# Hybrid attention and retention layer on 8 cores: panel products, key rotations, weight splits and exponentials become separate steps of one new order, and ScalarE evicts the own tiles

## The edit

- Products, rotations, splits and exponentials are steps of their own, written out in `schedule()`: `ka` is the product alone and `kE` the rotation on VectorE and GpSimd; `hi` and `lo` are the two halves of a split; `E0` and `E1` are the exponentials of the two maps.
- In a head with keys still to make, `S` is followed on TensorE by the queries and the keys of two heads later, and the rotation of those keys stands behind `W` and `T`. The splits of a key panel are made in the head before the one that multiplies it. Low parts of even and odd `ka` panels from panel 2 on go to VectorE and no longer to GpSimd.
- The rotations have two buffers each for the shuffled keys and queries.
- The first `va` product and its splits, the first own tiles and the first rotations change places; the own tiles are spread otherwise.
- `kr` is cut into `krA` and `krB`, and the scores of a retention head stand behind the first half of the next head's keys.
- ScalarE evicts all own tiles and the retention queries, as plain copies; GpSimd scales the gates by the norm afterwards, two at a time (`zs`).
- The 8 transposes of the new retention values and the 8 state updates are grouped; a panel takes the slot that is free first, and the other transfers stand between the loads by step.

Cut to its core (`kt` before is the first two heads' rotation; the methods that only change their grouping are left out):

```diff
-SPLIT_KINDS = ("ka", "va", "kr", "X")
-LEAD = 6
...
-    s = [("k01", 0), ("norm", 0), *take(4), ("bc", 0), ("kt", 0), *take(1), ("qa", 0), ("kt", 1), ("qa", 1),
-         ("sv", 0), *take(1), ("sw", 0), ("va", 0)]
-    for h in range(DH):
-        more = h + 2 < DH
-        s += [("S", h)] + take(1)
-        if h % 2 == 0:
-            s += ([("ka", h + 2)] if more else take(2)) + [("W", h)] + take(1) + [("T", h)]
-            s += ([("qa", h + 2)] if more else take(1)) + ([("sv", h // 2 + 1)] if more else []) + [("O", h)]
+    hi = lambda kind, *i: [("hi", (kind, j)) for j in i]
+    lo = lambda kind, *i: [("lo", (kind, j)) for j in i]
+    s = [("k01", 0), ("norm", 0), *take(1), *hi("va", 0, 1), *take(1), ("sv", 0), *lo("va", 0, 1), ("bc", 0), *take(2),
+         ("kE", 0), ("kE", 1), ("qa", 0), ("qa", 1), *hi("ka", 2), *lo("ka", 2), ("va", 0), ("sw", 0)]
+    for p in range(DH // 2):
+        h, g = 2 * p, 2 * p + 1
+        if g + 2 < DH:
+            s += [("S", h), ("E0", h), ("qa", h + 2), ("E1", h), *hi("ka", g + 2), ("ka", h + 2), ("W", h), *lo("ka", g + 2),
+                  ("T", h), ("kE", h + 2), *take(1), ("O", h), ("sv", p + 1), *hi("va", g + 1, g + 2)]
+            s += [("S", g), ("E0", g), ("qa", g + 2), ("E1", g), ("sw", p + 1), ("ka", g + 2), ("W", g), *lo("va", g + 1, g + 2),
+                  ("T", g), ("kE", g + 2), *take(1), ("O", g), *(hi("ka", g + 3) + lo("ka", g + 3) if g + 3 < DH else []),
+                  ("va", p + 1)]
         else:
-            if more:
-                s += [("ka", h + 2), ("W", h), ("sw", h // 2 + 1), ("T", h), ("qa", h + 2), ("O", h), ("va", h // 2 + 1)]
-            else:
-                s += take(2) + [("W", h)] + take(1) + [("T", h)] + take(1) + [("O", h), ("ret_tables", 0)]
+            s += [("S", h), *take(1), ("E0", h), *take(1), ("E1", h), *take(2), ("W", h), *take(1), ("T", h), *take(1), ("O", h)]
+            s += [("S", g), *take(1), ("E0", g), *take(1), ("E1", g), *take(1), *hi("kr", 0), *take(1), ("W", g), *lo("kr", 0),
+                  *hi("kr", 1), *take(1), ("T", g), *lo("kr", 1), *take(1), ("O", g), ("ret_tables", 0)]
     for i in range(RH):
-        s += [("kr", i)] + ([("oN", 0)] if i == 1 else []) + [("qr", i), *take(2 if i < 3 else 0), ("sc", i)]
+        after = [("kr", 2 * i + 2), ("kr", 2 * i + 3)] if i + 1 < RH else [("X", 0), ("X", 1)]
+        split = [*hi(after[0][0], after[0][1]), *lo(after[0][0], after[0][1]), *hi(after[1][0], after[1][1]), *lo(after[1][0], after[1][1])]
+        s += [("krA", i)]
+        if i == 0:
+            s += [("krE", 0), ("qr", 0), *split, ("krB", 0), *take(3), ("sc", 0), *take(1)]
+        else:
+            s += ([("sc", i - 1)] if i > 1 else [("oN", 0)]) + [("krE", i), ("qr", i), *split, ("krB", i)]
+    s += [*take(3), ("sc", RH - 1)]
     s += list(own)
-    s += [("pages", 0), ("gates", 0), ("X", 0), ("sig", 0), ("aT", 0), ("X", 1), ("sig", 1), ("X", 2), ("sig", 2)]
-    for d in range(3, 7):
-        s += [("saK", 2 * (d - 3)), ("X", d), ("saK", 2 * (d - 3) + 1), ("sig", d)] + ([("saS", 0)] if d == 4 else [])
-    s += [("X", 7), ("sig", 7), ("saS", 1), ("vr", 0), ("saW", 0), ("vT", 0), ("vr", 1), ("vr", 2), ("saT", 0), ("vr", 3),
-          ("saO", 0), ("rV", 0), ("rG", 0)]
+    s += [("pages", 0), ("aT", 0), *hi("X", 2)]
+    for d in range(KD):
+        s += [("X", d)] + ([*lo("X", d + 2)] if d + 2 < KD else []) + ([*hi("X", d + 3)] if d + 3 < KD else [])
+        s += [("zs", d), ("sig", d)]
+        if 3 <= d < 7:
+            s += ([("saS", 0)] if d == 5 else []) + [("saK", 2 * (d - 3)), ("saK", 2 * (d - 3) + 1)]
+    s += [("saS", 1), ("vr", 0), ("saW", 0), ("vT", 0), ("vr", 1), ("vr", 2), ("saT", 0), ("vr", 3),
+          ("saO", 0), ("rG", 0)]
     for h in range(1, RH):
-        s += [("vr", VE * h + e) for e in range(VE)] + [("rV", h), ("rG", h)] + ([("rK", 0), ("saX", 0)] if h == 1 else [])
-    s += [("pa", 0), ("pa", 1), ("rN", 0), ("pa", 2), ("rsO", 0), ("pa", 3), ("pa", 4), ("rB", 0), ("pa", 5), ("rsX", 0)]
+        s += [("vr", VE * h + e) for e in range(VE)] + [("rG", h)] + ([("rK", 0), ("saX", 0)] if h == 1 else [])
+    s += [("pa", 0), ("rV", 0), ("pa", 1), ("rN", 0), ("pa", 2), ("rsO", 0), ("pa", 3), ("pa", 4), ("rB", 0), ("pa", 5), ("rsX", 0)]
     s += [("rM", h) for h in range(RH)] + [("pa", 6), ("pa", 7)]
     for f in range(KD):
-        s += [("pb", f), ("rsS", f)]
+        s += [("pb", f)] + ([("rsS", f // 2 - 1)] if f in (2, 4) else [])
     s += [("wo", f) for f in range(KD)]
...
+def last_step(n):
+
+    kind, i = SOURCE[n]
+    if kind == "ka" and i < 2:
+        return AT["k01", 0]
+    if kind == "kr":
+        return AT["krA" if i % 2 == 0 else "krB", i // 2]
+    if kind in ("va", "qr", "pb", "gu"):
+        return AT[kind, i // 2]
+    if kind == "down":
+        return AT[kind, min(KD - 1, (KD * (i + 1) - 1) // NP_GU)]
+    if kind in ("gr", "gate"):
+        return AT["own", i if kind == "gr" else i + GA]
+    return AT[kind, i]
 def slot_table():
 
     slot, before, uses, last = [], [], [0] * (SLOTS + EXTRA), {}
-    ring = list(range(SLOTS))
     turn = []
+    free_at = [-1] * SLOTS
     for n in range(N_PANELS):
+        kind, i = SOURCE[n]
         if n == FIRST["vr", 8]:
-            ring = list(range(SLOTS, SLOTS + EXTRA)) + ring
-        s = ring.pop(0)
-        ring.append(s)
+            free_at += [AT["X", KD - 1]] * EXTRA
+        if kind == "va" and i % 2:
+            s = slot[-1] + 1
+        elif kind == "va":
+            s = min(range(SLOTS - 1), key=lambda s: (max(free_at[s:s + 2]), s))
+        else:
+            s = min(range(len(free_at)), key=lambda s: (free_at[s], s))
         slot.append(s)
         before.append(last.get(s))
         last[s] = n
+        free_at[s] = last_step(n)
         uses[s] += 1
         turn.append(uses[s])
     return slot, before, turn
 
 
 SLOT, BEFORE, TURN = slot_table()
-SPLIT = [n for n in range(N_PANELS) if SOURCE[n][0] in SPLIT_KINDS]
+SPLIT = [PANEL["ka", 0], PANEL["ka", 1]] + [PANEL[i] for kind, i in SCHEDULE if kind == "hi"]
 HOW = {n: m for m, n in enumerate(SPLIT)}
 
 
 def split_table():
 
-    high, low, by, count = {}, {}, {}, {"dve": 0, "pool": 0}
-    order = {}
-    for m, n in enumerate(SPLIT):
+    by, count, number = {}, {"dve": 0, "pool": 0}, {}
+    for n in [PANEL["ka", 0], PANEL["ka", 1]] + [PANEL[i] for kind, i in SCHEDULE if kind == "lo"]:
         kind, i = SOURCE[n]
-        at = max(0, USED_AT[n] - LEAD)
-        if m >= H_SLOTS:
-            at = max(at, USED_AT[SPLIT[m - H_SLOTS]] + 1)
-        if m:
-            at = max(at, high[SPLIT[m - 1]])
-        high[n] = at
-        low[n] = max(at, AT["sv", i // 2] + 1) if kind == "va" else at
-        if m:
-            low[n] = max(low[n], low[SPLIT[m - 1]])
-        by[n] = "pool" if (kind, i) == ("ka", 1) or kind == "ka" and i > 1 or kind in ("va", "kr", "X") and i % 2 else "dve"
+        by[n] = "pool" if low_on_pool(kind, i) else "dve"
         count[by[n]] += 1
-        order[n] = count[by[n]]
-    return high, low, by, order
-
-
-HIGH_AT, LOW_AT, LOW_BY, LOW_NO = split_table()
+        number[n] = count[by[n]]
+    return by, number
+
+
+def low_on_pool(kind, i):
+    return (kind, i) == ("ka", 1) or kind in ("va", "kr", "X") and i % 2 == 1
+
+
+LOW_BY, LOW_NO = split_table()
+
+
+def own_on_act(i):
+    return True
...
+    swaps = [swap[:, :], zg[:, N_OWN - 8:N_OWN, :].rearrange("p f n -> p (f n)")[:, 0:T]]
+    q_swaps = [q_swap[:, :], zg[:, N_OWN - 9, :]]
...
-        def splits(at_):
-            for n in SPLIT:
-                if HIGH_AT[n] == at_:
-                    act_high_panel(act, n)
+        def high_part(key):
+            act_high_panel(act, PANEL[key])
+
+        def own(i):
+            if not own_on_act(i):
+                return
+            key = ("own", i)
+            single_is_full(act, key)
+            nc.scalar.copy(zg[:, i, :], single(key)[:, 0:NO]).then_inc(free_single(key), 1)
+
+        def qr(i):
+            if i == 0:
+                act.wait_ge(rstd_ready, 2)
+            else:
+                act.wait_ge(rq_ready, i)
+            for ab in range(2):
+                key = ("qr", i, ab)
+                single_is_full(act, key)
+                nc.scalar.copy(rq_raw[:, ab, :], single(key)[:, 0:NO]).then_inc(free_single(key), 1)
 
         def first_keys(_):
...
-        def exps(h):
-            for c in range(2):
-                act.wait_ge(max_ready, 2 * h + c + 1)
-                nc.scalar.activation(s_sb[:, c, :], s_sb[:, c, :], ACT.Exp, bias=neg_max[:, c:c + 1],
-                                     accum_out=sums[:, c:c + 1]).then_inc(exp_done, 1)
+        def exps(h, c):
+            act.wait_ge(max_ready, 2 * h + c + 1)
+            nc.scalar.activation(s_sb[:, c, :], s_sb[:, c, :], ACT.Exp, bias=neg_max[:, c:c + 1],
+                                 accum_out=sums[:, c:c + 1]).then_inc(exp_done, 1)
...
-                 "fN": final_norm}
```

(183 more changed lines are left out.)

34 lines of the change are left out of this document (20 added, 14 removed).

## The program it belongs to

```python
xn = rms_norm(hp, norm_mix_g[l])
qa, ka, va, qr, kr, vr, gr, g_a, g_b = jnp.split(xn @ w_in, splits, axis=-1)   # T = 1024 prompt tokens + 8 new ones
qa, ka = partial_rope(qa, pos), partial_rope(ka, pos)        # 8 heads of 2 x 64; 16 of 64 channels are turned
qr, kr = ret_rotate(qr, pos), ret_rotate(kr, pos) * (RET_KEY_DIM ** -0.5)      # 4 heads of 256

def diff_scores(q, k, v, mask, lam):                          # per head: two maps
    s = jnp.einsum('bqhcd,bkhcd->bhcqk', q, k) * (DIFF_HEAD_DIM ** -0.5)
    p = jax.nn.softmax(jnp.where(mask, s, NEG_INF), axis=-1)
    w = p[:, :, 0] - lam * p[:, :, 1]
    return jnp.einsum('bhqk,bkhe->bqhe', w, v)

def ret_chunk(S, q, k, v, log_gamma):                         # 4 heads, values of 512
    qk = jnp.einsum('bihd,bjhd->bhij', q, k) * decay[None]
    o = jnp.einsum('bhij,bjhe->bihe', qk, v) + jnp.einsum('bihd,bhde->bihe', q * q_dec, S)
    S_new = jnp.exp(C * log_gamma) * S + jnp.einsum('bjhd,bjhe->bhde', k * k_dec, v)

a = rms_plain(oa) * subln_g * (1.0 - lam_init)
r = rms_plain(orr) * silu(gr)
m = sigmoid(gate_a + ba) * (a @ w_pa) + sigmoid(gate_b + bb) * (r @ w_pb)
hp = hp + m @ w_o
hp = hp + (silu(g) * u) @ w_down                              # g, u = rms_norm(hp) @ w_gu
```

## The kernel as it stood

| | before |
|---|---|
| measured time, median of 3 | 920.62 us (920.18 to 958.2) |
| span of the profiled execution, slowest core | 941.3 us |
| span of core 4 in it | 915.6 us, mean granted clock 0.932 |
| TensorE busy in it, slowest core | 805.9 us (86%) |
| VectorE, ScalarE, GpSimd busy, slowest core | 260.5, 170.9, 173.1 us |

### Its profile

The page is one execution under the profiler, slowest core; times in us unless marked ns, Lnnn a source line. Parts: engine busy times, 40 slices in busy tenths (PEclk is TensorE's granted clock), DMA queues, the critical chain, the costliest instruction groups (busy, mean ns, idle before and its releaser), DMA issues.

```text
span 941.3 us, 13323 instructions; the slowest of 8 cores (914.5 to 941.3 us)
## 1 busy us (share of the span) xinstructions
PE 805.9 (86%) x5762; PEld 766.1 (81%) x5762; DVE 260.5 (28%) x443; ACT 170.9 (18%) x310; POOL 173.1 (18%) x181
## 2 busy tenths in 40 slices
PE   5959856994599459989989997999989999999995
PEld 5949746983599359879879996998788889999995
DVE  4540433034202521344442333011214221211102
ACT  5311130113011201230201001454210002100001
POOL 5060123002310231011312105511000000122200
PEclk9978977997799778989989997999988888889998
DMA  7550400051004100661222313604976658888950
GB/s 241 203 176 32 140 26 1 2 167 45 1 1 154 59 1 1 189 201 38 97 90 69 112 52 100 220 1 131 331 235 186 188 176 263 257 240 244 286 164 24
DMA packets 39002, 121.01 MB, mean 129 GB/s; under 512 B 5280, under 2 KB 9504, under 8 KB 38688
## 3 DMA queue, kind: packets, MB, share of 16 engines
q1 hardware_dynamic: 37792, 115.96, 39.6%
q0 software_dynamic: 1152, 4.19, 1.4%
HBM read 116.11 MB, written 4.03 MB: 128 GB/s over the span
## 4 chain that ended last, share of the span: by engine, by line
PE 77%; DVE 11%; POOL 4%; issue 4%; ACT 2%; DMA 1%; DVEq 0%; SPq 0%; POOLq 0%; ACTq 0%
PE psum L480 23%; PE psum L517 20%; PE psum L623 10%; PE psum L872 8%; PE psum L698 5%; DVE s_sb L1316 2%; PE psum L674 2%; PE psum L635 2%; PE psum L654 2%; PE psum L644 2%; POOL w_l L469 2%; DVE s_sb L1300 1%; PE psum L837 1%; DVE swap L1255 1%; DMA raw<-in_w_ka 1%
## 5 line engine op out<-in xcount | busy, mean ns | idle before, releaser
L517 PE MATMUL psum<-x_hl,w_h 128*128 128x344 f32 x768 | 148.5, 330 | 44.8 <-POOL w_l L469 33.0
L517 PEld LDWEIGHTS psum<-x_hl,w_h 128*128 128x128 f32 x768 | 129.8, 196 | 45.7 <-issue 33.5
L480 PEld LDWEIGHTS psum<-x_own,raw 128*128 128x128 f32 x768 | 104.5, 212 | 21.5 <-DVE rq_raw L1343 8.8
L480 PE MATMUL psum<-x_own,raw 128*128 128x136 f32 x768 | 108.9, 304 | 13.1 <-DVE rq_raw L1343 8.2
L623 PE MATMUL psum<-w_h,x_hl 128*128 128x256 f32 x512 | 92.3, 284 | 0.0
L517 PE MATMUL psum<-x_hl,w_l 128*128 128x344 f32 x384 | 83.3, 326 | 0.0
L623 PEld LDWEIGHTS psum<-w_h,x_hl 128*128 128x128 f32 x512 | 79.6, 191 | 0.0
L623 PE MATMUL psum<-w_l,x_hl 128*128 128x256 f32 x256 | 72.3, 282 | 0.0
L469 POOL TENSOR_TENSOR w_l<-raw,w_h 128x1024 fp32r<-128x1024 f32 x19 | 45.8, 2417 | 127.3 <-ACT w_h L463 127.3
L517 PEld LDWEIGHTS psum<-x_hl,w_l 128*128 128x128 f32 x384 | 66.7, 195 | 0.0
L1605 POOL TENSOR_TENSOR swap<-swap,tables 128x1032 f32<-128x1032 f32 x8 | 20.0, 2495 | 191.5 <-DVEq L1257 165.0
(11 more groups left out here) (276 smaller groups left out, 1081.3 us busy)
## 6 DMA issues: line engine op xcount, KB each, us to landing
raw<-in_w_gu SPq DMA_DIRECT2D x26, 512.0 KB, 5.0
more<-in_w_gu SPq DMA_DIRECT2D x18, 512.0 KB, 5.3
raw<-in_w_gr SPq DMA_DIRECT2D x16, 512.0 KB, 6.9
raw<-in_w_gate SPq DMA_DIRECT2D x16, 512.0 KB, 4.8
more<-in_w_down SPq DMA_DIRECT2D x12, 512.0 KB, 5.5
raw<-in_w_vr SPq DMA_DIRECT2D x10, 512.0 KB, 10.9
raw<-in_w_down SPq DMA_DIRECT2D x10, 512.0 KB, 5.5
x_raw<-in_x_t SPq DMA_DIRECT2D x8, 516.0 KB, 11.2
```

The costliest lines, as they stand in the source:

```text
L480: last = pe.matmul(out, block_of(n, k), moving(k), start=k == 0, stop=k == KD - 1)
L517: last = pe.matmul(wide_thirds(key)[:, c, :], w[:, k, :], x_hl[:, k, part, c * C3:(c + 1) * C3], start=k == 0 and j == 0, stop=k == KD - 1 ...
```

## On the chip

The kernel now needs 16.8% less time.

The changed kernel takes 765.88 us (median of 4 runs, 764.69 to 786.77). It takes 0.832 of the time before, with a 95% interval of 0.829 to 0.834: 155 us less than about 920.5. The forecast was 824 us with a range from 806 to 850, so the direction was right and the size was short by 58 us.

What follows compares the result with a forecast made beforehand. TensorE was taken to bound the kernel, standing idle for its inputs where the change acts. Waits 70, clock 7, start 10 and retention 10 sum to 97 us, from 920.6 to 824 us, range 806 to 850.

Steps and rivals of the forecast that it cites:

- The waits in the heads: Attention heads: transposes' waits for combined weights and odd keys' waits for GpSimd's low parts go, 70 of 74.9 us.
- The clock: Odd heads' key products: 11.33 us behind dense work, not 13.67 behind an idle stretch; three such pairs give 7 us.
- The start: Start of the kernel: putting the first values ahead of the rotations should give 10 us.
- Retention: Retention: query copies held TensorE for 8.2 us and scores waited for rotations; the skew gives another 10 us or so.
- From the query copies on to the end nearly nothing changes: Kernel from retention's query copies to its end: no product is removed and nearly nothing changes, so no gain was counted.
- The way to the other side: ScalarE's in-order own-tile evictions come late and stop TensorE, some 4 us in thirty steps: 940 us; chance of slower 0.02.
- the two terms of 10 us: First values ahead of the rotations at the kernel's start, 10 us, and the skew in retention, 10 us or so.

## Looking back

### Why the prediction was right in direction and too small

**The main cause of the outcome.** The kernel got 155 us faster because TensorE no longer pauses in the six attention heads that still make keys. That stretch fell from 311.7 to 213.8 us. Some 92 of these 98 us are waits that went and the slow clock behind them; the other 5.5 are three own tiles (products for the core's own columns) that moved to later stages. Two orders made the pauses. VectorE rotated the new keys before it combined the two softmax maps; with that order alone put back into the changed kernel it took 823.3 us, 57 more on its cores. The splits for odd heads stood behind the exponentials, right ahead of their product; with them put back there, and GpSimd making the odd key panel's low part, it took 36 to 39 us more. With both put back the stretch was 97.9 us longer than in the changed kernel, at a clock of 0.86, and the kernel took 862.5 us.

**The waits in the heads: right.** The prediction counted 70 of the 74.9 us that transposes and odd key products waited (41.9 and 33.0 us). All of it went, 71.3 us of it in the six heads and 3.6 in the last pair, since between scores and transposes there are now at least 13.4 us of query tile and key product. One part of each wait for the combined weights (5.6 us in even heads, 7.1 in odd ones) was not seen: combining the maps took 3.27 us of VectorE while GpSimd did its half of the rotation, and takes 1.29 us where GpSimd is idle. The instruction ended 1.1 us after GpSimd's. The Trainium skill, GPSIMD Engine Reference, section Specifications, says that GpSimd shares its SBUF interfaces with VectorE and that instructions of VectorE with two SBUF inputs contend with it. The trace agrees, by 3.27 against 1.29 us.

**The clock: the step that failed most.** The prediction saw that a key product behind a pause took 13.67 instead of 11.33 us and counted three of these, 7 us. Those three gave their 7 us. But every product behind every pause was slow: the six transposes took 1.97 instead of 0.87 us each and the tiles behind them 2.53 to 3.01 instead of 1.85. In the six heads the busy time fell by 26.6 us (240.4 to 213.8); less the 5.5 us of the three tiles, 21 are clock. The changed kernel with both orders put back shows the same 21 with the same products (234.85 against 213.79). In the whole kernel busy time fell by 46.6, of which 10.3 are the grouped small products below, so some 36 us are clock where 7 were counted. This was tested by itself: products without use in the pauses of the kernel before raised the clock of the stretch from 0.86 to 0.99 and saved 19 us, while the waits for data stayed. The granted clock of 0.86 in a stretch with 23% idle time had said so beforehand.

**The start: half the size, and for another reason.** It was to give 10 us by the first values ahead of the rotations, and gave 20.7 (74.7 to 54.0). About 4 us of this are two own tiles that moved to later stages, and the stretch is at a clock of 1.00 instead of 0.93. The first value product does not stand ahead of the rotations: in the changed kernel's chain VectorE's part of both rotations ends just before it. Gone from the chain are GpSimd's rotations of two heads one behind the other, up to 65.3 us, and the panel's transfer of 5.5 us behind the store of these keys. Which share each has was not tested, so the cause stays open between them.

**Retention: right in kind.** 10 us were expected, 12.7 came (158.1 to 145.4), with three own tiles more, so some 18 on equal work. TensorE's wait of 8.2 us for the query copies is gone, and so are the waits behind the rotations. No run here takes these apart.

**"From the query copies on to the end nearly nothing changes": wrong.** The three stages behind retention gave 5.9, 4.2 and 7.3 us, 17.4 together. The largest part is grouping, 10.3 us. Eight updates that each use 8 rows cost 1.05 us each when they stood apart, and 1.07 us for four when they stood together; with them set apart again the stretch went from 32.2 to 39.5 us and the kernel took about 7 us more. Grouping the turning of the new retention values took its products from 4.1 to 1.1 us. The weighed tokens lost 3.6 us of pauses and ran at a clock of 1.00 instead of 0.98.

**The way to the other side: it did not come, and the other choice would have cost.** The prediction feared that own tiles on ScalarE, in its fixed order, would stop TensorE. It waited 3.0 us for them in all. On VectorE they would have stopped it: with the own tiles back there the changed kernel took 784.4 us, 19 more. My theory ahead of that run, that it makes no difference who evicts them, was wrong as well. This also bears on the last pair of heads, for which the prediction had nothing: 31.8 us after, 37.9 with VectorE, and 38.1 before with two tiles fewer.

Put together: 98 instead of 77 us in the heads, 21 instead of 10 at the start, 13 instead of 10 in retention, and 24 instead of nothing in the last pair and behind retention. By kind, on core 4, the 58 us that the forecast was short are some 29 of clock, 10 of grouping and 19 of idle time, if the two terms of 10 us are taken as idle time.

### What to carry to other kernels

When engines walk one list, ask for each result which instruction its engine does just ahead of it, and put the one that TensorE needs next first: here moving a rotation behind four short instructions was worth 57 us. Count a pause of TensorE twice, as idle time and as slow products behind it; the granted clock of the stretch shows the second term, and the busy time at a clock of 1.00 is what this order reached in the six heads (213.79 of 213.8 us). Before lengths of stages are compared, count the products in each, since an order also moves work between them. Give the eviction of short tiles to an engine with no long instructions ahead of them, and let small products on different row groups stand together.

### What the runs showed of the hardware

- Behind pauses of 5.6 to 11 us TensorE was at its lower level of 1.2 GHz: in the transposes after a wait the granted clock was 0.50, they took 1.97 us and not 0.87, and the stretch had a granted clock of 0.86. With the pauses filled the clock of that stretch was 0.99, and with none 1.00. The Trainium skill, TensorE: Matmul & The Clock Gate, section HAM oscillation — how this bites in real kernels, tells of the same loss for a kernel that waits for transfers between short bursts; here the waits were for other engines, and the trace agrees.
- A TensorE that was busy 213.25 to 213.80 of 213.8 us on the eight cores kept a clock of 1.00 on all of them.
- Four products that contract 8 rows each, at partitions 0, 32, 64 and 96, ran in 1.07 us together where one takes 1.05 us. The 16 products that turn the new retention values, which write 8 partitions each at 0, 32, 64 and 96, fell from 4.1 to 1.1 us when they alternated between these places. The Trainium skill, TensorE: Matmul & The Clock Gate, section Part 3: Packing small matmuls — row/col tiling, says that products on different tiles of the array overlap; the trace agrees for both groups.
- VectorE's combination of two maps of 1024 elements (both in SBUF) took 1.29 us alone, and 3.27 or 3.47 us when GpSimd had begun an instruction of 2.4 us on SBUF just before; it then ended 1.1 us after GpSimd's.
